# Eight-core hybrid encoder block: 20 of 32 tiles of x transposed by DMA instead of TensorE, and the first head's weights loaded later

### Which function is being tuned?

```
def rmsnorm(x, g):
    y = x * rsqrt(mean(x * x, axis=-1) + EPS)
    return y * g

h = rmsnorm(x, norm_g)                     # x: (8, 4096, 1024) float32
proj = h @ w_in
q, k, v, z_a, lr_f, lr_b, b_gate, c_gate, h_c, z_c = split(proj)
g_f = log_sigmoid(lr_f @ w_gk_f + b_gk_f) / 16     # the same for g_b
o = gla(q, k, v, g_f) + flip(gla(flip(q, k, v, g_b), strict))   # 4 heads, 128 x 256
y_a = rmsnorm(o, gla_norm_g) * silu(z_a)
u = c_gate * h_c
y_c = b_gate * (conv3(u, conv_w) + conv_b) * silu(z_c)          # 1024 channels
out = rmsnorm(x + concat(y_a, y_c) @ w_out, final_g)
```

### Which lines change?

The first twelve tiles of x go as before. From tile 12 on, `xg_scale` on DVE multiplies the tile by its reciprocal root mean square and by `norm_g`, held as a row in all partitions (`grow`, a new load of 512 KB), and one DMA transpose per tile, issued by SyncE, writes it into `hT`; TensorE's transposes, DVE's evacuations and GpSimd's scalings of these 20 tiles go. `xn` has three buffers instead of two; the constant `gexp` shares memory with `spf` and `spb`, and the junk output of the sums of squares with `cumf`. SyncE issues the load of tile t+4 behind the transpose of tile t. The weights of the gates and of the first head are asked for in beat 12 instead of beat 4. The diff leaves out the hunks of the host's argument list and of declarations that only allocate.

```diff
--- before.py
+++ after.py
@@ -45,6 +45,14 @@
 
 
 NB = 32 + 64 * NH
+
+
+TX = 12
+
+
+def x_dmas(g, r):
+
+    return sum(1 for t in range(TX, 4 * g + 4) if t % 3 == r)
 
 
 def parts_of_beats():
@@ -160,8 +169,10 @@
         kd = [sb("kf", [128, S], BF16), sb("kb", [128, S], BF16)]
         v = sb("v", [128, NT, 256], BF16)
         lrT = sb("lrT", [128, S], BF16)
-        spf = sb("spf", [128, 512], F32)
-        spb = sb("spb", [128, 512], F32)
+        sp = sb("sp", [128, 1024], F32)
+        spf, spb = sp[:, 0:512], sp[:, 512:1024]
+
+        gexp = sp.rearrange("p (c s) -> p c s", c=KC)
         cumf = sb("cumf", [128, 512], F32)
         cumb = sb("cumb", [128, 512], F32)
         sgz = [sb("sgz%d" % i, [128, 512], F32) for i in range(2)]
@@ -216,9 +227,8 @@
 
         with ExitStack() as p1:
             xt = [sb("xt%d" % i, [128, D], F32, p1) for i in range(4)]
-            xn = [sb("xn%d" % i, [128, D], BF16, p1) for i in range(2)]
-            gexp = sb("gexp", [128, KC, 128], F32, p1)
-            junkx = sb("junkx", [128, D], BF16, p1)
+            xn = [sb("xn%d" % i, [128, D], BF16, p1) for i in range(3)]
+            grow = sb("grow", [128, D], F32, p1)
             maskf = sb("maskf", [128, 128], F32, p1)
             wlr = sb("wlr_sb", [128, KC, 32], BF16, p1)
         sst = sb("sst", [128, NT, 256], BF16)
@@ -239,6 +249,7 @@
         s_x = [sem("x_loaded%d" % i) for i in range(4)]
         s_ss, s_ln, s_rstd = sem("sumsq_done"), sem("ln_done"), sem("rstd_done")
         s_xn, s_xT, s_hT = sem("xn_done"), sem("xT_psum"), sem("hT_done")
+        s_grow, s_hTd = sem("grow_loaded"), [sem("xn%d_transposed" % i) for i in range(3)]
         s_lr, s_lrT = sem("lr_psum"), sem("lrT_done")
 
         s_pc = [sem("conv_psum_%s" % n) for n in ("z", "h", "c", "b")]
@@ -291,13 +302,17 @@
                     if t >= 2:
                         e.wait_ge(s_hT, t - 1)
                     for c in range(KC):
-                        ins = e.transpose(pbh[4 + t % 2][:, c * 128:(c + 1) * 128], xn[t % 2][:, c * 128:(c + 1) * 128], ident[:])
+                        ins = e.transpose(pbh[4 + t % 2][:, c * 128:(c + 1) * 128], xn[t % 3][:, c * 128:(c + 1) * 128], ident[:])
                     ins.then_inc(s_xT, 1)
 
                 def conv(u, p):
                     c, g = cg(u)
                     if u < 16:
-                        e.wait_ge(s_hT, 4 * (g + 1))
+                        if 4 * g < TX:
+                            e.wait_ge(s_hT, min(4 * (g + 1), TX))
+                        if 4 * g + 4 > TX:
+                            for r in range(3):
+                                e.wait_ge(s_hTd[r], 16 * x_dmas(g, r))
                     if g == 0:
                         e.wait_ge(s_wc[c % 2][p], 16 * (c // 2 + 1))
                     if u:
@@ -339,7 +354,7 @@
                         e.wait_ge(s_lrT, g + 1)
                     if h == 0 and G == 0:
                         e.wait_ge(s_wgx, 16)
-                        e.wait_ge(s_hT, NT)
+                        e.wait_ge(s_hT, TX)
                     else:
                         e.wait_ge(s_zs, n_part[Z])
                         e.wait_ge(s_ef1, NG * h + G)
@@ -526,7 +541,7 @@
                         conv_z0(3)
                     else:
                         conv(*PARTS[b][0])
-                    if b + 4 < NT:
+                    if b + 4 < TX:
                         x_tr(b + 4)
                     if b == 30:
                         q_proj(0, 0, 7)
@@ -604,7 +619,7 @@
 
                 def rms_x(t):
                     e.wait_ge(s_x[t % 4], 16 * (t // 4 + 1))
-                    rms(xt[t % 4][:], D, junkx[:])
+                    rms(xt[t % 4][:], D, junkx)
 
                 def conv(u, p):
                     if p == Z:
@@ -697,6 +712,7 @@
                     e.wait_ge(s_ln4, t + 1)
                     e.activation(out=rstd, in_=lnv, func=AF.Exp, scale=-0.5).then_inc(s_rstd4, 1)
 
+                junkx = cumf.bitcast(BF16)[:, :]
                 out_junk = conv_rest[:, 0:512].bitcast(BF16)
                 e.wait_ge(s_pad, 1)
                 e.activation(out=stat4[:, 0:1], in_=stat4[:, 1:2], func=AF.Exp).then_inc(s_tab, 1)
@@ -759,9 +775,21 @@
             def _(e):
                 def x_scale(t):
                     e.wait_ge(s_rstd, t + 1)
-                    if t >= 2:
-                        e.wait_ge(s_xT, t - 1)
-                    e.tensor_scalar(out=xn[t % 2][:], in0=xt[t % 4][:], scalar1=stat_cols(t)[2], scalar2=None, op0=ALU.mult).then_inc(s_xn, 1)
+                    if t >= 3:
+                        e.wait_ge(s_xT, t - 2)
+                    e.tensor_scalar(out=xn[t % 3][:], in0=xt[t % 4][:], scalar1=stat_cols(t)[2], scalar2=None, op0=ALU.mult).then_inc(s_xn, 1)
+
+                def xg_scale(t):
+                    if t == TX:
+                        e.wait_ge(s_grow, 16)
+                        e.wait_ge(s_xn, TX)
+                    e.wait_ge(s_rstd, t + 1)
+                    if t - 3 < TX:
+                        e.wait_ge(s_xT, t - 2)
+                    else:
+                        e.wait_ge(s_hTd[t % 3], 16 * ((t - 3 - TX) // 3 + 1))
+                    e.scalar_tensor_tensor(out=xn[t % 3][:], in0=xt[t % 4][:], scalar=stat_cols(t)[2], in1=grow[:],
+                                           op0=ALU.mult, op1=ALU.mult).then_inc(s_xn, 1)
 
                 def h_evac(t):
                     e.wait_ge(s_xT, t + 1)
@@ -953,8 +981,10 @@
                         scan_b(0, 0)
                     for u, p in before(b, 1):
                         conv(u, p)
-                    if b + 4 < NT:
+                    if b + 4 < TX:
                         h_evac(b + 4)
+                    if TX <= b + 5 < NT:
+                        xg_scale(b + 5)
                     for u, p in before(b, 2):
                         taps(u, p)
                     if b == 31:
@@ -1052,10 +1082,10 @@
 
                 def x_scale(t):
                     e.wait_ge(s_rstd, t + 1)
-                    e.wait_ge(s_xT, t - 1)
+                    e.wait_ge(s_xT, t - 2)
                     if t == 4:
                         e.wait_ge(s_xn, 4)
-                    e.tensor_scalar(out=xn[t % 2][:], in0=xt[t % 4][:], scalar1=stat_cols(t)[2], scalar2=1.0,
+                    e.tensor_scalar(out=xn[t % 3][:], in0=xt[t % 4][:], scalar1=stat_cols(t)[2], scalar2=1.0,
                                     op0=ALU.mult, op1=ALU.mult).then_inc(s_xn, 1)
 
                 def halo(u):
@@ -1118,7 +1148,8 @@
                     if i % 4 == 0:
                         e.wait_ge(s_D, 2 * (NG * h + i // 4 + 1))
                     if h == 0 and i == 0:
-                        e.wait_ge(s_hT, NT)
+                        for r in range(3):
+                            e.wait_ge(s_hTd[r], 16 * x_dmas(NG - 1, r))
                         e.wait_ge(s_lr, NG)
                     e.wait_ge(s_st, s + 1)
                     e.tensor_scalar(out=sst[:, m, :], in0=s32[s % 3][:], scalar1=Dall[:, h % 2, n:n + 1], scalar2=1.0,
@@ -1175,11 +1206,12 @@
                 e.wait_ge(s_x[3], 16)
                 load_conv_part(0, B)
                 load_conv(1)
+                e.dma_start(out=grow[:], in_=ng_d.partition_broadcast(128)).then_inc(s_grow, 16)
                 x_scale(4)
                 for b in range(32):
-                    if b + 5 < NT:
+                    if b + 5 < TX:
                         x_scale(b + 5)
-                    if b == 4:
+                    if b == 12:
                         e.dma_start(out=wgx[:], in_=wgx_d).then_inc(s_wgx, 16)
                         load_head(0)
                     for u, p in before(b, 1):
@@ -1311,10 +1343,13 @@
                 for t in range(1, 4):
                     e.dma_start(out=xt[t][:], in_=x_d[t * 128:(t + 1) * 128, :]).then_inc(s_x[t], 16)
                 for b in range(-4, 32):
-                    if b + 8 < NT:
-                        t = b + 8
-                        e.wait_ge(s_xn, t - 3)
-                        e.dma_start(out=xt[t % 4][:], in_=x_d[t * 128:(t + 1) * 128, :]).then_inc(s_x[t % 4], 16)
+                    if b + 4 < NT:
+                        t = b + 4
+                        e.wait_ge(s_xn, t + 1)
+                        if t >= TX:
+                            e.dma_start_transpose(out=h_tile(t), in_=xn[t % 3][:]).then_inc(s_hTd[t % 3], 16)
+                        if t + 4 < NT:
+                            e.dma_start(out=xt[t % 4][:], in_=x_d[(t + 4) * 128:(t + 5) * 128, :]).then_inc(s_x[t % 4], 16)
                     if b >= 3:
                         for u, p in before(b, 3):
                             yc_store(u, p)
```

More of the change, by code:

```diff
@@ L119, in build @@
     wo_d = nc.dram_tensor("wo", [16, 128, D], F32, kind="ExternalInput").ap()
+    ng_d = nc.dram_tensor("norm_g", [D], F32, kind="ExternalInput").ap()
     fg_d = nc.dram_tensor("final_g", [D], F32, kind="ExternalInput").ap()
@@ L1392 @@
```

(2 more changed lines are left out.)

### What did one profiled run look like?

The page is one execution under the profiler, slowest core; times in us unless marked ns, Lnnn a source line. Parts: engine busy times, 40 slices in busy tenths (PEclk is TensorE's granted clock), DMA queues, the critical chain, the costliest instruction groups (busy, mean ns, idle before and its releaser), DMA issues.

```text
span 1201.7 us, 25611 instructions; the slowest of 8 cores (1195.2 to 1201.7 us)
## 1 busy us (share of the span) xinstructions
PE 1146.8 (95%) x5968; PEld 553.2 (46%) x6088; DVE 748.3 (62%) x1350; ACT 694.8 (58%) x1802; POOL 467.7 (39%) x760
## 2 busy tenths in 40 slices
PE   5999999999999999999999999999999899999996
PEld 3445444444544444444444444544444344444443
DVE  4666766655767666577776665767766355554553
ACT  5667556665557766565666666567687333333332
POOL 4555454444443444444444444434456311111110
PEclk9999999999999999999999999999999899999998
DMA  9874051114663311166523114544354866676652
GB/s 225 179 186 149 21 95 43 40 54 85 126 136 78 71 40 41 53 124 136 116 58 76 39 42 84 117 109 90 66 133 144 264 200 205 218 212 213 201 203 88
DMA packets 127760, 143.07 MB, mean 119 GB/s; under 512 B 50944, under 2 KB 100224, under 8 KB 127104
## 3 DMA queue, kind: packets, MB, share of 16 engines
q1 hardware_dynamic: 115232, 107.54, 32.5%
q0 software_dynamic: 12384, 33.89, 12.8%
HBM read 101.87 MB, written 46.14 MB: 123 GB/s over the span
## 4 chain that ended last, share of the span: by engine, by line
PE 78%; DMA 6%; ACT 6%; issue 6%; DVE 3%; POOL 1%; DVEq 0%; ACTq 0%; SPq 0%; another core or an unknown queue 0%; POOLq 0%
PE pb L308 27%; PE pb L489 16%; PE pb L400 15%; PE pb L383 4%; PE pb L366 4%; PE pb L499 3%; DMA xt<-x 2%; DMA wc<-wcv 2%; PE pb L412 1%; ACT pb L599 1%; PE pb L466 1%; DMA t_scratch<-zc 1%; PE pb L435 1%; DMA ystg<-ytok 1%; PE pb L471 1%
## 5 line engine op out<-in xcount | busy, mean ns | idle before, releaser
L308 PE MATMUL pb<-hT,wc 128*128 128x512 bf16 x1989 | 466.2, 379 | 6.4 <-DMA wc<-wcv 3.4
L308 PEld LDWEIGHTS pb<-hT,wc 128*128 128x128 bf16 x2040 | 194.7, 98 | 216.5 <-issue 9.8
L400 PE MATMUL pb<-whvz_sb,hT 128*128 128x512 bf16 x995 | 237.4, 379 | 1.4
L489 PE MATMUL pb<-hT 128*128 128x512 bf16 x877 | 200.5, 383 | 1.0
L400 PEld LDWEIGHTS pb<-whvz_sb,hT 128*128 128x128 bf16 x1024 | 98.1, 98 | 107.1 <-issue 0.6
L489 PEld LDWEIGHTS pb<-hT 128*128 128x128 bf16 x896 | 88.3, 99 | 107.3 <-issue 3.1
L871 DVE SCALAR_TENSOR_TENSOR s<-s,Dall,pb 128x256 f32<-128x256 f32 x240 | 113.9, 475 | 36.4 <-PE pb L412 22.1
L682 ACT ACTIVATE attm<-pb 128x128 bf16<-128x128 f32 x128 | 35.2, 275 | 165.5 <-PE pb L445 157.8
L1124 POOL TENSOR_SCALAR sst<-s,Dall 128x256 bf16<-128x256 f32 x124 | 61.1, 495 | 175.8 <-DVE s L871 142.5
L1135 POOL TENSOR_SCALAR s2c<-s,Dall 128x256 bf16<-128x256 f32 x124 | 68.0, 548 | 151.8 <-DVE s L871 134.5
L1141 POOL TENSOR_TENSOR zc<-zc,sgz 128x512 f32<-128x512 f32 x64 | 95.4, 1491 | 68.1 <-ACT sgz L675 67.8
(11 more groups left out here) (115 smaller groups left out, 1818.5 us busy)
## 6 DMA issues: line engine op xcount, KB each, us to landing
xt<-x SPq DMA_DIRECT2D x32, 512.0 KB, 5.6
x<-x SPq DMA_DIRECT2D x32, 512.0 KB, 4.2
out<-r POOLq DMA_DIRECT2D x32, 512.0 KB, 3.2
t_scratch<-zc SPq DMA_DIRECT2D x56, 256.0 KB, 2.0
t2i<-t_scratch SPq DMA_DIRECT2D x112, 128.0 KB, 2.9
wc<-wcv POOLq DMA_DIRECT2D x32, 256.0 KB, 7.8
hT<-yT_scratch SPq DMA_DIRECT2D x8, 1024.0 KB, 10.0
yT_scratch<-yc SPq DMA_DIRECT2D x48, 128.0 KB, 3.2
```

The lines of the kernel that those rows point to most:

```text
L308: ins = e.matmul(pb[p][:, :], lhsT=wc[c % 2][p][:, k, :], rhs=h_grp(g, k), start=(k == 0), stop=(k == KC - 1))
L400: ins = e.matmul(pb[bank][:, :], lhsT=h_blk(n, k), rhs=whvz[:, k, :], start=(k == 0), stop=(k == KC - 1))
L489: ins = e.matmul(pb[bank][:, :], lhsT=yt_c(t // 4, c, c + 1)[:, 0, (t % 4) * 128:(t % 4 + 1) * 128], rhs=wo_t(c)[:, half * 512:(half + 1) ...
```

### How fast was the old version?

| | us |
|---|---|
| median of 3 runs | 1206.48 |
| lowest and highest | 1205.06, 1209.29 |
| the profiled execution's own time | 1203.28 |
| its span on the slowest core | 1201.7 |
| TensorE (PE) busy in the span | 1146.8 |
| VectorE (DVE) busy | 748.3 |
| ScalarE (ACT) busy | 694.8 |
| GpSimd (POOL) busy | 467.7 |

### What was predicted before the run?

TensorE was taken to set the pace in the first 32 beats and stay the bound. The terms -8.8 + 2 + 4 - 1.3 gave -4.1 us, so 1202 us, between 1194 and 1211; faster 0.5, within 0.3% 0.32, slower 0.18.

### What happened to the run time?

New time over old: 1.0178, so slower.

The change made the kernel slower: by a ratio of 1.0178, 95% interval [1.0098, 1.0257], or some 21 us. The median of all four runs is 1297.45 us because in two of them the cores of one die ran at a granted clock near 0.84, which also happens to the kernel before; the ratio is that of the other two, at 1222.91 and 1233.20 us. The run of 1222.91 us is the one profiled, its cores span 1208.6 to 1221.3 us.

What follows compares the result with a forecast made beforehand.

Steps and rivals of the forecast that it cites:

- TensorE gains 8.8 us by losing twenty tiles' transposes: First 32 beats: each tile's eight transposes delay TensorE's projections by 0.44 us; twenty tiles fewer save 8.8 us.
- nothing later absorbs a gain: After the first 32 beats: the 8.8 us saved reach the kernel's end, since TensorE stays the bound.
- The time left for a transpose, 4.3 us: Group's last tile: of about 7.4 us before its first projection, scaling ends 3.1 us in, leaving some 4.3 us.
- Waits of 2 us in all beside the x loads: Five groups of tiles: TensorE waits up to 1 us in each for DMA transposes, about 2 us in all.
- The time forecast for one transpose there, 4.5 to 5.5 us: A group's last DMA transpose, queued behind x loads that take 5.6 us, was estimated at 4.5 to 5.5 us.
- The head's weights cost 4 us in one or two groups: First head's 3 MB loading under the transposes: should cost one group, perhaps two, about 4 us in all.
- The prediction's way to the other side: Slow transposes make TensorE wait 2.7 us three times, 6.7 us twice, 21 us: near 1217 us; slower had chance 0.18.
- Early x and conv weights, relieved, give back 1.3 us: Kernel start: with the head's weights asked for later, early x and conv weights give back about 1.3 us.

### Why was the prediction wrong?

**The main cause.** The prediction expected 1202 us, 0.4% faster; the kernel became about 1.8% slower. The last DMA transpose of a group of four tiles has about 2.7 us between the end of the scaling and the moment TensorE needs the tile, and it takes 3.1 us on DMA engines that have little else to do. The change puts 20 of them into the one stretch in which the x tiles, and now the first head's 3 MB too, pass through the same 16 DMA engines. TensorE then waited 16.3 to 29.1 us a core, and its clock fell. The sum comes out: in the mean of six cores 22.3 us of waits and 4.9 us at the lower clock, less 8.6 us that TensorE gained, are 18.6 us of the 19.0 by which the first 32 beats grew. With the head's weights asked for as early as before, and nothing else undone, the ratio to the kernel before fell from 1.0178 [1.0098, 1.0257] to 1.0076 [1.0053, 1.0100], and the end of the first 32 beats came 13.5 us earlier. With the loads of x left out as well, that end came another 8.5 us earlier, 3.0 us ahead of the kernel before. So in this order, of the 19.0 us lost in this phase, 13.5 are the collision with the weights, 8.5 the x loads, and -3.0 the transposes by themselves. The two losses depend on each other: with the loads of x left out first, they are worth 11.7 us and the weights 10.3. Either way the sign does not hang on the weights alone, as with the weights early the kernel was still 0.76% slower. What else the change moved (the row of norm_g, a third buffer, the scaling on DVE) was in place in the run that ended this phase ahead, so it is not the cause of the loss.

**TensorE gains 8.8 us by losing twenty tiles' transposes: right for its own work.** Four beats took 16.25 us before. With the transposes alone on DMA they took 15.64 us from 87.14 to 102.78, of which 1.11 was a wait: 14.53, so 1.7 us less for each of five groups, 8.6 in all. That nothing later absorbs a gain is not shown: with the first 32 beats done 3.0 us sooner the ratio of the whole kernel was 0.9994 [0.9979, 1.0010].

**The time left for a transpose, 4.3 us: too large.** The prediction put the end of the scaling about 3.1 us into its beat. With nothing beside the transposes, the group's first projection could have begun at 87.14 - 0.81 = 86.33 us; the scaling ended at 83.61, which leaves 2.7 us. That is some 4.7 us into the beat, two beats and a low-rank projection (7.4 us) ahead of 86.33. In the beat before, DVE had stood idle 1.35 us for ScalarE's statistics of its tile, and the two taps, the C and B products and the scaling then follow in one row. So even the transpose of 3.1 us makes TensorE wait about 1 us for each group, 3.7 to 5.2 us in all. That is half of the gain, gone before anything else is in the engines.

**Waits of 2 us in all beside the x loads: mis-sized.** With the weights early, waits of 7.2 to 12.1 us a core remained, and the clock cost 1.5 to 4.3 us more: enough by itself to use up the gain. The time forecast for one transpose there, 4.5 to 5.5 us, was fair: the last ones of the first four groups took 6.6, 3.2, 4.2 and 4.2 us in the mean of the cores. What was wrong is the time left, 2.7 us and not 4.3; and in the first group a transpose took longer than forecast, 5.4 to 8.0 us, without the weights beside it. One reason could be the DMA share (the time of all packets, as a share of the 16 engines' time), which the prediction did not add up: 0.50 for the x loads before and 0.41 for the transposes. That is argued, not shown.

**The head's weights cost 4 us in one or two groups: the largest miss.** The prediction had read a transpose of 11.16 us beside the second head's weights. Against its own 4.3 us that is a wait of 6.9 us for each group that meets the weights, and it took 4 us in all. Measured, one group waited 6.5 to 22.1 us, 13.0 in the mean, and the weights' share of the loss is 13.5 us. Two things came together. A transpose in flight beside the weights took 18.1 to 27.0 us to land. And the last one was delayed before it was even issued: SyncE was held for 13.6 us in the issue of an x tile (4.1 to 19.6 us by core), with that transpose behind it in its order. The prediction's way to the other side, 1217 us by waits of 21 us, came nearer. But that its sum was met (21.0 us in the mean of the cores) is luck: it had 2.7 us in three groups and 6.7 in two, and no cost of the clock; measured were 2.2 to 6.4 us, then 6.5 to 22.1, 0.7 to 1.4, 1.5 to 3.6 and at most 0.4.

**Left out: the clock.** Behind the long waits TensorE ran at a lower granted clock for a while (0.54 and 0.58 in the rows from 72 to 80 us, behind a wait of 4.08 us). 64 matmuls that take 13.97 us took up to 17.15; over the four groups that is 3.8 to 6.0 us a core. Transfers that come late are paid for twice.

**Early x and conv weights, relieved, give back 1.3 us: wrong.** Beat 8 starts at 54.8 us after and at 54.7 before. The new row of norm_g, 512 KB, loads in their place and took 23.6 us to land, but it need not be the reason: with only the request of the weights moved, and no such row, beat 8 started at 55.5 us.

**Why the same delays did no harm before.** With only the request of the weights moved and the transposes left on TensorE, the weights were 20.7 us on their way, x tiles took 9.1 us, and the time was unchanged, ratio 1.0003 [0.9992, 1.0015] (1.9 us in the first 32 beats). An x tile is asked for beats ahead; only what is produced and needed within two beats has nothing to spare. The Trainium skill, DMA: Bandwidth & Descriptors, section "Issuing engines are not separate DMA queues", says that transfers started by different engines run on the same 16 DMA engines and interleave. The trace agrees: weights issued by GpSimd delayed transposes issued by SyncE, although these have a queue of their own.

**What it was not.** The form of the transfer is not the main cause of the collision. With plain copies of the same 256 KB in 256-byte pieces instead of the transposes TensorE waited 7.7 to 10.4 us in that group, and in 2 KB rows still 5.9 to 9.5 us. Nor is the hold of SyncE: with the 2 KB rows no issue took more than 1.5 us. The Trainium skill, Advanced Engine Details and Errata, section "X-Bar Transpose (TRN2)", says that transpose DMAs are as fast as regular ones. On quiet engines the trace comes near it: 3.1 us for the fastest transpose, 2.9 us for the fastest copy in the same pieces. Under load the transposes did worse, with 21.0 us of waits in the mean against 14.4, by one profile of each. Why SyncE's issues are held, and longest with transposes and x loads together, stays open.

### What carries over to other kernels?

Before work is moved from a busy engine to DMA, write down two numbers for the stretch: the time from when the data is ready to when it is needed, against the landing time when other transfers run, and the DMA share that is already there plus the share that the new transfers need. Here 2.7 against 3.1 us said no before anything else was in flight, and 0.50 + 0.41 left little. A bulk load goes where no transfer with little slack runs; the same 3 MB cost nothing in the kernel's time beside transfers that are asked for beats ahead.

### What did the runs show of the hardware?

- The issue of a DMA can hold its engine: 13.6 us for one x tile's load on SyncE, 19.6 us on another core, against 0.56 us as a rule, while transposes, x tiles and GpSimd's weights were in flight. Without the x tiles it was held for 7.5 to 11.5 us, with plain copies in 256-byte pieces for 3.6 to 7.5 us, with copies in 2 KB rows for 1.5 us at most.
- Beside 3 MB of weights and the x tiles, a transpose of 256 KB took up to 27.0 us to land.
- A DMA share above 1 can go with little traffic: 1.20 at 113 GB/s with transposes, x tiles and weights together; 1.03 at 258 GB/s on core 0 with copies in 2 KB rows instead.
- The fastest transfers of 256 KB from SBUF to SBUF landed in 3.1 us transposed, 2.9 us copied in 256-byte pieces and 2.3 us in 2 KB rows.
- TensorE's granted clock was 0.50, the level of 1.2 GHz, in the rows from 96 to 108 us; it had stood idle since 91 us. Matmuls ran again from 107 us on, and from 112 us the clock was 1.00.
